# Other row capacities and another order for the ranked experts of a mixture-of-experts stage

## The chip, the cores and the metric

One core of one Trainium2 chip runs the whole kernel. The metric is the time of one execution in microseconds of device time, the median of several runs.

## The reference

The kernel computes two layers of a decoder trunk for 512 prompt tokens and 32 sample tokens, all in float32, width 1024. The attention and recurrence halves are not touched here. What matters is the mixture of experts that ends each layer: every token goes to 2 of 16 experts.

```python
def hier_moe(xn, w_r1, b_r1, w_r2, b_r2, w_gate, w_up, w_down):
    ...
    y = jnp.zeros_like(xt)
    for e in range(N_EXPERTS):
        h = jax.nn.silu(xt @ w_gate[e]) * (xt @ w_up[e])
        y = y + (h * gates[:, e:e + 1]) @ w_down[e]
    return y.reshape(b, t, d)
```

The gates are zero for all but two experts of the token's best group of four. Each of the three matrices of an expert is 1024 x 512 or 512 x 1024, 2 MB.

## The kernel before

Each layer projects, runs attention and the recurrence, projects back, and then routes. The experts' token rows are gathered into one array of rows, in which each expert owns a stretch of fixed capacity (`CAPS`): experts 0 and 1 own 96 rows each, and the other 14 are ranked by their token count at run time and take the capacities of `RANK_CAPS` by rank, laid out in the order of `ORDER`. The array is cut into `TILES` tiles of 128 rows, and TensorE runs for each tile gate and up, the transposes of the next tile's rows, the previous tile's down and the transpose of this tile's hidden values. A tile that spans several experts is cut into row parts of 32, 64 or 128 rows, each with its own expert's weights (`tile_parts`). The 48 weight matrices of a layer stream through seven slots of 2 MB; a slot is loaded again when the last tile that uses its matrix is done (`weight_plan`, `last_use`). An expert with more tokens than its capacity gets further tiles of 64 rows in a loop at run time (`extra_tiles`).

```python
def tile_parts(t):
    cuts = [(j, max(BASES[j] - P * t, 0), min(BASES[j + 1] - P * t, P)) for j in range(NE)]
    cuts = [(j, lo, hi) for j, lo, hi in cuts if lo < hi]
    width = min(min(hi - lo for _, lo, hi in cuts), P)
    return [(j, a, a + width) for j, lo, hi in cuts for a in range(lo, hi, width)]
...
            def gate_up(l, t):
...
                parts = tile_parts(t)
                for k, what in enumerate(("gate", "up")):
...
                    for c in range(DC):
                        for e, a, z in parts:
                            x = mm(bank[2 + k][a:z, :], xeT[T_ % 2][:, c, a:z], weights((what, l, e), DC)[:, c, :], start=(c == 0), stop=(c == DC - 1))
```

Of the kernel before, what the change touches and what calls it, by code (L numbers as in the profile page):

```python
# [38 lines left out]
XCAP = 64  # L39
FIXED = 2  # L40
RANKS = NE - FIXED
ORDER = (7, 1, 2, 3, 8, 9, 10, 0, 4, 5, 6, 11, 12, 13)
RANK_CAPS = (160, 128) + (96,) * 5 + (64,) * 7
CAPS = (96,) * FIXED + tuple(RANK_CAPS[r] for r in ORDER)
BASES = tuple(sum(CAPS[:j]) for j in range(NE + 1))
YROWS = BASES[NE]
# [36 lines left out]
def constants():  # L83
# [3 lines left out]
    for i in range(PT):  # L87
# [20 lines left out]
        "tie": np.broadcast_to(NE - 1.0 - np.arange(FIXED, NE)[None, :], (P, RANKS)),  # L108
        "ranked": np.broadcast_to(np.array([[BASES[FIXED + ORDER.index(r)] for r in range(RANKS)] + list(RANK_CAPS)]), (P, 2 * RANKS)),
        "tile_rows": np.broadcast_to(P * np.arange(TILES + 1)[None, :], (P, TILES + 1)),  # L110
# [66 lines left out]
def build(nc, t_in, t_out):  # L177
# [4 lines left out]
    with ctx:  # L182
# [365 lines left out]
        def _(sp):  # L548
            with nc.allow_non_contiguous_dma(reason="small parameter columns"):
# [10 lines left out]
                def load_w(n):  # L560
# [9 lines left out]
                    elif j >= FIXED:  # L570
                        sp.wait_ge(order_ok, l + 1)
                        r = ORDER[j - FIXED]
                        e = sp.value_load(ordi[0:1, r:r + 1], min_val=0, max_val=NE - 1)
# [1585 lines left out]
```

How the kernel before makes its waits and increments, by code:

```python
        def extra_tiles(eng, ready, body):  # L525
            eng.wait_ge(rk_ok, ready)
            n = eng.value_load(nxi[0:1, 0:1], min_val=0, max_val=MAXX)
            with eng.If(0 < n):
                with eng.Fori(0, MAXX) as t:
                    with eng.If(t < n):
                        body(t)
                        eng.sem_inc(passed, 1)
# [5 lines left out]
        def wwait(eng, key):  # L540
            slot, n = where[key]
            eng.wait_ge(wl[slot], 16 * n)
# [4 lines left out]
        @block.sync  # L547
# [12 lines left out]
                def load_w(n):  # L560
                    what, l, j, slot = plan[n]
                    cnt = where[(what, l, j)][1]
                    if cnt > 1:
                        before = next(k for k, v in where.items() if v == (slot, cnt - 1))
                        sp.wait_ge(*last_use(before))
                    if what == "in":
                        src = t_in["w_in"][l, :, SPLITS[j] * WB:(SPLITS[j] + 1) * WB]
                    elif what == "out":
                        src = t_in["w_o"][l, :, j * WB:(j + 1) * WB]
                    elif j >= FIXED:
                        sp.wait_ge(order_ok, l + 1)
                        r = ORDER[j - FIXED]
                        e = sp.value_load(ordi[0:1, r:r + 1], min_val=0, max_val=NE - 1)
                        src = t_in["w_" + what][l, bass.ds(e, 1)].rearrange("o k n -> (o k) n")
# [24 lines left out]
                for n in range(1, 4):  # L599
                    load_w(n)
                sp.wait_ge(par, 16 * NPAR)
                per = len(plan) // L
```

## Time and profile before

| | |
|---|---|
| time, median of 3 | 1731.19 us (1730.22 to 1732.85) |
| the profiled execution | 1731.19 us, span 1729.0 us |
| PE busy | 1480.3 us (86%) |
| DVE busy | 642.3 us (37%) |
| ACT busy | 268.9 us (16%) |
| POOL busy | 156.9 us (9%) |
| HBM | 401.70 MB read, 31.59 MB written, 251 GB/s over the span |

Line L1060 is the gate and up matmul, L1084 the down matmul, L1045 the transpose of the gathered rows, L1069 that of the hidden values, L1207 the gate and up matmul of the overflow loop. The expert stage of the first layer lies at about 575 to 845 us of the span, that of the second at about 1420 to 1695 us. Busy times of the matmuls of several parts of a tile overlap, so the length of a stretch says more than the sum of its matmuls.

### The profile page before, as it was taken

The numbers are of one execution on the slowest core, as the hardware profiler recorded it, in microseconds if no ns is written. First come the engines' busy times: TensorE is split into PE (matmuls) and PEld (weight loads), VectorE is DVE, ScalarE is ACT, GpSimd is POOL, SyncE is SP. The second block draws the span as 40 slices with busy tenths as digits, with TensorE's granted clock in tenths as the row PEclk, the third lists the DMA queues.
The fourth block names the chain that finished last, engine by engine and source line by source line (L and its number), as shares of the span: only waits on it lengthen the run. The fifth ranks groups of instructions, "written<-read, shape, count | busy, mean of one in ns | idle before, by whom it ended". The sixth has DMA issues, their size and how long they took to land. (4 is left out here: it accounts for less than half of the span.)

```text
span 1729.0 us, 30440 instructions
## 1 busy us (share of the span) xinstructions
PE 1480.3 (86%) x12246; PEld 805.1 (47%) x12246; DVE 642.3 (37%) x1494; ACT 268.9 (16%) x586; POOL 156.9 (9%) x214
## 2 busy tenths in 40 slices
PE   6999997666899999998599999956688989999980
PEld 3448774344645433433244677734564453433330
DVE  2223666674512500000242157677743243000004
ACT  2012331102101010101111133210120110100112
POOL 1010000122100000000200000003211000000002
PEclk9999998788989999999799999978888989999995
DMA  8431128799970699999752211587999219999985
GB/s 234 187 139 53 50 74 287 255 343 336 310 281 28 235 394 411 411 411 410 287 186 82 77 49 50 179 301 281 374 321 349 96 42 396 408 411 411 411 331 179
DMA packets 171775, 435.29 MB, mean 252 GB/s; under 512 B 23857, under 2 KB 23858, under 8 KB 171634
## 3 DMA queue, kind: packets, MB, share of 16 engines
q1 hardware_dynamic: 155650, 377.10, 58.7%
q0 software_dynamic: 15984, 56.24, 8.7%
q8 instruction: 98, 1.61, 0.4%
q14 instruction: 43, 0.35, 0.1%
HBM read 401.70 MB, written 31.59 MB: 251 GB/s over the span
## 5 line engine op out<-in xcount | busy, mean ns | idle before, releaser
L1060 PE MATMUL bank<-wslots,heads 128*32 128x512 f32 (+2 forms) x1024 | 238.6, 594 | 10.8 <-DMA wslots<-in_w_up 5.3
L758 PE MATMUL bank<-xT,wslots 128*128 128x272 f32 x1024 | 242.4, 393 | 1.5 <-ACT heads L1333 0.8
L758 PEld LDWEIGHTS bank<-xT,wslots 128*128 128x128 f32 x1024 | 191.4, 190 | 42.2 <-issue 4.9
L1060 PE MATMUL bank<-hgrn,heads 128*32 128x512 f32 (+2 forms) x640 | 186.5, 599 | 2.8 <-DMA wslots<-in_w_up 2.8
L712 PE MATMUL bank<-wslots,xT 128*128 128x512 f32 x384 | 173.8, 607 | 6.4 <-DMA wslots<-in_w_in 4.7
L1972 DVE TENSOR_TENSOR temps<-temps,bank 128x512 f32<-128x512 f32 x22 | 15.1, 688 | 424.1 <-PE bank L1060 424.1
L1653 DVE STREAM_TRANSPOSE wslots<-wslots 128x1024 f32<-128x1024 f32 x128 | 153.1, 1225 | 0.8
L1060 PEld LDWEIGHTS bank<-wslots,heads 128*32 128x32 f32 (+2 forms) x1024 | 74.8, 127 | 105.2 <-issue 100.6
L1011 PE MATMUL bank<-wslots,xT 128*128 128x512 f32 x256 | 116.4, 616 | 6.2 <-DMA wslots<-in_w_o 4.3
L712 PEld LDWEIGHTS bank<-wslots,xT 128*128 128x128 f32 x384 | 72.7, 194 | 95.1 <-issue 90.1
L1084 PE MATMUL bank<-wslots,temps 128*64 128x512 f32 (+2 forms) x384 | 113.0, 594 | 0.0
L816 PE MATMUL bank<-wslots,smalls 32*32 32x512 f32 x2048 | 84.8, 695 | 24.3 <-DVE wslots L1653 24.3
L1060 PEld LDWEIGHTS bank<-hgrn,heads 128*32 128x32 f32 (+2 forms) x640 | 56.7, 126 | 79.2 <-issue 79.2
L1011 PEld LDWEIGHTS bank<-wslots,xT 128*128 128x128 f32 x256 | 50.1, 198 | 69.9 <-issue 67.7
L859 PE MATMUL bank<-wslots,heads 128*32 128x128 f32 x1472 | 55.0, 293 | 27.4 <-DMA wslots<-in_cache_v 23.3
L1084 PE MATMUL bank<-xT,temps 128*32 128x512 f32 (+2 forms) x224 | 70.6, 594 | 0.0
L816 PEld LDWEIGHTS bank<-wslots,smalls 32*32 32x32 f32 x2048 | 37.9, 112 | 59.1 <-issue 25.7
L2039 POOL TENSOR_TENSOR hgrn<-hgrn 128x256 f32<-128x256 f32 (+1 forms) x56 | 45.6, 814 | 161.7 <-PE bank L975 103.3
L1084 PE MATMUL bank<-hgrn,temps 128*32 128x512 f32 (+1 forms) x288 | 56.6, 594 | 1.8 <-DMA hgrn<-in_w_down 1.0
L859 PEld LDWEIGHTS bank<-wslots,heads 128*32 128x32 f32 x1472 | 42.3, 117 | 33.9 <-DMA wslots<-in_cache_v 27.1
L2044 POOL DMA_DIRECT2D y_scratch<-heads x22 | 12.6, 573 | 483.9 <-ACT heads L1413 483.9
L692 PE MATMUL bank<-cst,temps 128*128 128x128 f32 (+1 forms) x160 | 24.0, 298 | 37.3 <-DVE temps L1458 29.1
(318 smaller groups left out, 1649.9 us busy)
## 6 DMA issues: line engine op xcount, KB each, us to landing
wslots<-in_cache_k SPq DMA_DIRECT2D x256, 256.0 KB, 4.2
wslots<-in_cache_v SPq DMA_DIRECT2D x184, 256.0 KB, 4.6
wslots<-in_w_gate SPq DMA_DIRECT2D x20, 2048.0 KB, 14.4
wslots<-in_w_up SPq DMA_DIRECT2D x20, 2048.0 KB, 16.7
wslots<-in_w_down SPq DMA_DIRECT2D x16, 2048.0 KB, 17.8
wslots<-in_w_in SPq DMA_DIRECT2D x14, 2048.0 KB, 9.9
hgrn<-in_w_up SPq DMA_DIRECT2D x10, 2048.0 KB, 16.1
hgrn<-in_w_gate SPq DMA_DIRECT2D x10, 2048.0 KB, 16.8
```

What stands on the lines that cost most here:

```text
L692: x = tr(bank[j][:, c * P:c * P + r], xn[i % 2][0:r, k * P:(k + 1) * P], ident[0:r, 0:r])
L712: x = mm(bank[2 + m % 2][:, :], xT[:, c, tok(i)], w[:, c, :], start=(c == 0), stop=(c == DC - 1))
L758: x = mm(bank[6 + g % 2][:, 0:HALF], w[:, c, h * P:(h + 1) * P], xT[:, c, half * HALF:(half + 1) * HALF], start=(c == 0), stop=(c == DC - 1))
L816: x = mm(bank[SCORE_BANKS[a]][32 * h:32 * h + 32, :], qp[r, q0:q0 + 32], kring[r, u:z + 1:z - u, :, c0:c0 + 32], start=(i == 0 and d == 0) ...
L859: x = mm(bank[5][32 * h:32 * h + 32, i * HD:(i + 1) * HD], ptq[:, 4 * q + j, 32 * h:32 * h + 32], vquad[V_HOME[v]][:, j, h, :], start=Fals ...
L1011: x = mm(bank[2 + s][:, :], oT[:, c, tok(i)], w[:, c, :], start=(c == 0), stop=(c == DC - 1))
L1060: x = mm(bank[2 + k][a:z, :], xeT[T_ % 2][:, c, a:z], weights((what, l, e), DC)[:, c, :], start=(c == 0), stop=(c == DC - 1))
L1084: x = mm(bank[5 + n][a:z, :], hT[T_ % 2][:, c, a:z], weights(("down", l, e), 4)[:, c, n * WB:(n + 1) * WB], start=(c == 0), stop=(c == 3))
L1653: tell(V.transpose(two, two), kt_ok)
L1972: link(V.tensor_tensor(hgt, silu[T_ % 2], bank[3][:, :], ALU.mult), hg_ok)
L2039: link(G.tensor_tensor(k[:, :, 0, :], k[:, :, 0, :], f[:, :, 1, 0:1].to_broadcast([P, j, b]), ALU.mult), hK)
L2044: G.dma_start(y_d[t * P:(t + 1) * P, :], yt[T_ % 2]).then_inc(y_st[T_ % 2], 16)
```

## The change

Two tables change. The capacities by rank get a second 128, seven instead of five 96, and four instead of seven 64; the order in which the ranks are laid out changes with them. `TILES`, the sum of the capacities divided by 128, goes from 1408 / 128 = 11 to 1536 / 128 = 12; the plan of the slots and the bases follow from the tables.

```diff
@@ -39,8 +39,8 @@
 XCAP = 64
 FIXED = 2
 RANKS = NE - FIXED
-ORDER = (7, 1, 2, 3, 8, 9, 10, 0, 4, 5, 6, 11, 12, 13)
-RANK_CAPS = (160, 128) + (96,) * 5 + (64,) * 7
+ORDER = (10, 1, 3, 4, 11, 0, 9, 5, 6, 12, 2, 7, 8, 13)
+RANK_CAPS = (160, 128, 128) + (96,) * 7 + (64,) * 4
 CAPS = (96,) * FIXED + tuple(RANK_CAPS[r] for r in ORDER)
 BASES = tuple(sum(CAPS[:j]) for j in range(NE + 1))
 YROWS = BASES[NE]
```

## Rows read from the trace of the kernel before

**Rows 1.** Engines in both expert stages (clock, DMA share, GB/s last); TensorE's waits, layer 1.

```profile
575.00:845.00 270.00, 258.26 (x1502) 98.83 (x1501) 33.03 (x75) 25.82 (x44) 16.91 (x22) 0.99 0.98 391
1420.00:1695.00 275.00, 256.26 (x1488) 97.08 (x1486) 32.48 (x72) 25.82 (x44) 18.97 (x25) 0.98 0.96 381
...
PE bank L1060 <- DMA wslots<-in_w_up: 3.9, 2, 2.7
PE bank L1060 <- DMA hgrn<-in_w_gate: 2.1, 1, 2.1
```

**Rows 2.** The chain of waits, layer 1: start, us, what.

```profile
1467.56 13.73 PE bank L1060 x32
1482.24 7.02 PE bank L1084 x32
1489.84 13.87 PE bank L1060 x128
```

**Rows 3.** The query for the overflow loop's gate and up line.

```profile
nothing on L1207; most used: ['L816', 'L859', 'L1060', 'L966', 'L758', 'L1084', 'L617', 'L712', 'L1011', 'L1045', 'L692', 'L719', 'L788', 'L1025', 'L769', 'L969', 'L989', 'L573', 'L578', 'L1069', 'L743', 'L779', 'L1363', 'L612', 'L1653']
```

## The prediction

> In each layer's expert stage the change acts on TensorE, and TensorE sets its length. Over the stage's stretches of the two layers PE is busy 258.26 of 270 us and 256.26 of 275 us at a granted clock of 0.99 and 0.98, although the DMA engines are nearly full as well (391 and 381 GB/s) [rows 1].
>
> The new capacities add up to 1536 rows instead of 1408, so each layer runs 12 tiles of 128 rows instead of 11. A tile costs the same whether one expert has it or four parts share it. In the chain the gate and up matmuls take 13.73 us for a tile of one part and 13.87 us for one of four, down 7.02 us, and with the transposes a tile takes 22.3 us, from the gate of one (1467.56) to the gate of the next (1489.84) [rows 2]. All this is on TensorE's queue and so on the path: 2 x 22.3 = 44.6 us added.
>
> Nothing is removed in exchange. The overflow loop executed nothing before [rows 3], and every rank's capacity stays or grows, so there was no overflow tile to save. The weights stay 48 loads per layer. The end of a layer (stores, gather, sum) keeps its length.
>
> What may come back are TensorE's waits for weights, 3.9 and 2.1 us and two more of about 1 us, 8 us in layer 1 [rows 1]; layer 0 has about as much. The same transfers now have 22 us more, and the new order asks for at most one new pair of experts in every third tile. But seven slots serve the stage, and a tile shared by two experts holds most of them, so part of the waits stays. I take 4 us per layer as returned: 44.6 - 8 = 37 us, 1768 us.
>
> The strongest way to a time that is not slower: if the weight stream, at 411 GB/s in the middle of the stage, really set the pace, the added tile would fit into it and the time would stay at about 1731 us; the small waits speak against it.
>
> I predict 1768 us, range 1758 to 1778. Chances: faster 0.01, within 0.2% 0.02, slower 0.97.

## The result and the profile after

The changed kernel takes 1763.24 us (median of 4, 1760.59 to 1765.03) against 1732.02 us (median of 4, 1730.22 to 1734.84): a ratio of 1.0183, 95% interval 1.0163 to 1.0203. It is slower by 31.2 us. The profiled execution took 1765.03 us, span 1763.4 us.

The page after: the busy times of the engines.

```profile
span 1763.4 us, 31110 instructions
PE 1523.3 (86%) x12558; PEld 821.5 (47%) x12558; DVE 646.4 (37%) x1500; ACT 273.3 (15%) x594; POOL 158.6 (9%) x218
HBM read 402.75 MB, written 32.64 MB: 247 GB/s over the span
```

TensorE is busy 43 us more and keeps its share of 86%. The weights are the same bytes; the extra megabyte in each direction is rows of the added tiles.

The list of TensorE's waits in the expert stage of layer 1 after, 1425 to 1720 us (engine, tile and line, releaser: us in total, times, longest), to be read beside [rows 1]:

```profile
PE bank L1060 <- DMA hgrn<-in_w_up: 2.0, 1, 2.0
PE bank L1060 <- DVE heads L1847: 1.9, 2, 1.1
...
PE bank L1084 <- ACT temps L1416: 0.7, 1, 0.7
```

Before, four entries named a weight load, 8.1 us together; one of 2.0 us is left.

The waits before had a second cost, TensorE's clock. The first matmul of the last tile before, layer 1, with the wait ahead of it in brackets, and then the stretches of one microsecond behind it (the last three columns are granted clock, DMA share and GB/s):

```profile
1652.13 0.81 PE L1060 MATMUL bank<-xT,heads 128*64 128x512 f32 x1 [2.08 <-DMA hgrn<-in_w_gate]
```

```profile
1652.00:1653.00 1.00, 0.87 (x4) 0.49 (x6) 0.00 (x0) 0.00 (x0) 0.00 (x0) 0.71 1.00 401
1653.00:1654.00 1.00, 1.00 (x5) 0.33 (x3) 0.00 (x0) 0.00 (x0) 0.00 (x0) 0.50 1.01 401
1654.00:1655.00 1.00, 1.00 (x4) 0.30 (x2) 0.00 (x0) 0.00 (x0) 0.00 (x0) 0.50 1.03 418
1655.00:1656.00 1.00, 1.00 (x5) 0.31 (x3) 0.00 (x0) 0.00 (x0) 0.00 (x0) 0.58 1.04 426
```

Behind that wait of 2.08 us the clock falls to its lower level, 1.2 instead of 2.4 GHz. Over these four stretches that costs 0.29 + 0.50 + 0.50 + 0.42 = 1.7 us. Layer 0 loses the same 1.7 us in its last tile. After the change the clock stays at the upper level through both stages; the stage of layer 1:

```profile
1446.80:1712.00 265.20, 261.76 (x1592) 98.87 (x1592) 31.29 (x65) 26.87 (x46) 15.28 (x21) 1.00 0.97 385
```

The chain of waits after, layer 1 (start, us, what), the same places as [rows 2]:

```profile
1485.87 13.74 PE bank L1060 x32
...
1500.56 7.02 PE bank L1084 x32
...
1508.16 13.87 PE bank L1060 x128
```

From gate to gate it is again 1508.16 - 1485.87 = 22.3 us, so a tile costs what it did; there is one more of them in each layer. The overflow loop's line has no instruction after either.

TensorE's timeline gives each stage's length, from its first gate matmul to the start of its last down. The second layer, before and then after:

```profile
1428.49 7.07 PE L1060 MATMUL bank<-wslots,heads 128*32 128x512 f32 x64 [1.10 <-DVE heads L1847]
...
1679.10 7.09 PE L1084 MATMUL bank<-hgrn,temps 128*64 128x512 f32 x32 [0.99 <-DMA hgrn<-in_w_down]
```

```profile
1446.81 3.64 PE L1060 MATMUL bank<-wslots,heads 128*32 128x512 f32 x32 [1.10 <-DVE heads L1847]
...
1712.05 7.09 PE L1084 MATMUL bank<-wslots,temps 128*64 128x512 f32 x32 [0.69 <-ACT temps L1416]
```

That is 250.6 us before and 265.2 us after. Read the same way in every kernel of this study (us; the rest is the span less both stages):

| kernel | tiles | stage, layer 0 | stage, layer 1 | rest of the span |
|---|---|---|---|---|
| before | 11 | 250.3 | 250.6 | 1228.1 |
| changed | 12 | 264.9 | 265.2 | 1233.3 |
| new capacities, old order | 12 | 271.3 | 271.4 | 1231.2 |
| new order, old capacities | 11 | 267.3 | 268.0 | 1226.1 |
| before, half the weight bytes in layer 1 | 11 | 250.1 | 240.8 | 1240.0 |
| changed, half the weight bytes in layer 1 | 12 | 265.1 | 263.0 | 1224.3 |
| before, stand-in matmuls ahead of tile 8 | 11 | 270.9 | 270.4 | 1234.7 |
| before, stand-in matmuls ahead of the last down | 11 | 274.9 | 274.7 | 1229.7 |

Twice in the table two kernels run the same code in a stage, and its length repeats within 0.2 us (250.3 and 250.1; 264.9 and 265.1). The rest of the span runs the same work in all eight but for the few steps that handle the rows of a further tile, and it differs by 15.7 us between single executions. The longest and the shortest rest belong to the two kernels with half of the bytes; ahead of the first stage, where both run the same work, they take 593.4 us at a mean granted clock of 0.90 and 580.1 us at 0.92, so 13.3 of the 15.7 us lie in code that the change doesn't touch, and they go with the clock. So the stages are compared by their lengths, and the change adds 2 x 14.6 = 29.2 us in them; the other 2 us of the 31.2 are within what the rest of the span varies.

### The profile page after: what moved, and what is told of

The parts are those of the page before. It is cut to its first block and busy times, and to the rows that moved or that the text cites. A ratio compares the mean times of both kernels' runs of the same rounds, so it can differ in the third digit from the quotient of the medians.

```text
span 1763.4 us, 31110 instructions
## 1 busy us (share of the span) xinstructions
PE 1523.3 (86%) x12558; PEld 821.5 (47%) x12558; DVE 646.4 (37%) x1500; ACT 273.3 (15%) x594; POOL 158.6 (9%) x218
## 5 line engine op out<-in xcount | busy, mean ns | idle before, releaser
L1060 PE MATMUL bank<-wslots,heads 128*32 128x512 f32 (+2 forms) x1088 | 266.1, 593 | 7.5 <-DMA hgrn<-in_w_up 3.8
L1060 PE MATMUL bank<-hgrn,heads 128*32 128x512 f32 (+2 forms) x704 | 182.8, 593 | 0.0
L1084 PE MATMUL bank<-wslots,temps 128*32 128x512 f32 (+2 forms) x544 | 141.3, 594 | 1.4 <-ACT temps L1416 1.4
L1060 PEld LDWEIGHTS bank<-wslots,heads 128*32 128x32 f32 (+2 forms) x1088 | 85.6, 127 | 116.8 <-issue 112.0
L1084 PEld LDWEIGHTS bank<-wslots,temps 128*32 128x32 f32 (+2 forms) x544 | 43.6, 129 | 48.3 <-issue 45.7
L1084 PE MATMUL bank<-xT,temps 128*32 128x512 f32 (+1 forms) x192 | 56.6, 594 | 0.0
```

Of the source, the lines that this page charges most:

```text
L1084: x = mm(bank[5 + n][a:z, :], hT[T_ % 2][:, c, a:z], weights(("down", l, e), 4)[:, c, n * WB:(n + 1) * WB], start=(c == 0), stop=(c == 3))
```

## The experiments

### New capacities with the old order

```diff
-RANK_CAPS = (160, 128) + (96,) * 5 + (64,) * 7
+RANK_CAPS = (160, 128, 128) + (96,) * 7 + (64,) * 4
```

> The new capacities with the old order of the ranks: 12 tiles per layer. Theory (a tile of 22.4 us of TensorE time is added per layer, and about 8 us of waits for weights are given back because the same 48 loads have longer): the order matters little, each expert stage is 265 us long from its first gate to its last down as in the changed kernel, against 250.5 before, and the whole takes 1757 to 1768 us. Rival (the new order is what gives the waits back or costs time elsewhere): with the old order the waits of 8 to 10 us per layer stay, the stage takes about 273 us and the whole about 1777 us.

Measured: 1775.50 us, ratio 1.0241 (1.0218 to 1.0264). The stages are 271.3 and 271.4 us, and the tile periods in between are 22.3 to 22.6 us except at the end. TensorE's timeline there:

```profile
1692.98 0.61 PE L1060 MATMUL bank<-xT,heads 128*64 128x512 f32 x1 [1.14 <-DMA hgrn<-in_w_gate]
...
1704.40 8.63 PE L1060 MATMUL bank<-wslots,heads 128*64 128x512 f32 x32 [4.33 <-DMA wslots<-in_w_up]
```

The theory as it stood falls here: the added tile with the old order costs 271.4 - 250.6 = 20.8 us of the stage, so only 1.5 of its 22.3 us come back. The waits in the middle of the stage (tiles 5 and 8, counted from 0) are gone, but those of the last tile stay. The rival was nearer: the order does matter, by 6.3 us per layer between this kernel and the changed one. Nearly all of it lies in the last tile: from its gate to its down this kernel takes 28.2 us in layer 1 and the changed one 22.2 us. The wait of 4.33 us is one part of these 6.0 us. The other is the clock: the up matmuls behind the wait take 8.63 us where 7.09 us are usual, at this granted clock:

```profile
1704.00:1708.00 4.00, 3.60 (x10) 1.27 (x12) 0.00 (x0) 0.00 (x0) 0.00 (x0) 0.57 1.03 410
```

The DMA queue's view says what the last tile waits for. First this kernel, then the changed one (start of the issue, us, what; the seven slots lie in the buffers wslots, hgrn and xT):

```profile
1670.64 0.37 SPq L578 DMA_DIRECT2D xT<-in_w_gate  x1
1677.01 0.37 SPq L578 DMA_DIRECT2D hgrn<-in_w_gate  x1
1678.22 6.14 SPq L578 DMA_DIRECT2D wslots<-in_w_up  x2
```

```profile
1636.32 4.08 SPq L578 DMA_DIRECT2D wslots<-in_w_gate  x1
1643.28 2.89 SPq L578 DMA_DIRECT2D wslots<-in_w_up  x1
1650.69 0.68 SPq L578 DMA_DIRECT2D hgrn<-in_w_up  x1
...
1665.54 0.37 SPq L578 DMA_DIRECT2D wslots<-in_w_gate  x1
1666.76 4.04 SPq L578 DMA_DIRECT2D xT<-in_w_up  x1
```

With the old order the last tile (128 rows) is shared by experts 14 and 15, and neither has been used before: two gates and two ups are issued in 14 us, behind other loads. The chain of waits ends on the last up, first in this kernel and then in the kernel before, which has the same last tile:

```profile
1683.87 20.39 DMA wslots<-in_w_up
...
1704.40 8.63 PE bank L1060 x32
```

```profile
1642.08 21.34 DMA wslots<-in_w_up
...
1663.56 7.09 PE bank L1060 x32
```

By the plan of the slots this load takes the slot that the up of the tile just ahead frees (its matmuls end at 1683.12 in this kernel). From there TensorE would reach the last up after one set of transposes, a down, a second set of transposes and a gate, about 16 us (an estimate from the same chain: 1.2 + 7.0 + 0.6 + 7.0), while the load needs 20.4 us to land. A load of 2.1 MB at 411 GB/s is 5.1 us of traffic (an estimate), so these 20.4 us are about the time of four loads, those in line ahead of it and itself. So this wait is built into the order, however much time lies ahead of it. In the changed kernel the same load takes the slot that the down of tile 8 frees, well ahead of the up of tile 10 (its issue ends at 1670.8, and its matmuls begin 26 us later), and the last tile waits for no weight. With the new order expert 14 already has rows in the tile before. The one pair that still waits there is 13 and 14 in the last tile but one, and the last tile needs only expert 15 anew.

### New order with the old capacities

```diff
-ORDER = (7, 1, 2, 3, 8, 9, 10, 0, 4, 5, 6, 11, 12, 13)
+ORDER = (10, 1, 3, 4, 11, 0, 9, 5, 6, 12, 2, 7, 8, 13)
```

> The new order of the ranks with the old capacities: 11 tiles per layer. One tile then spans three experts, and five loads get their slot only two steps of TensorE's queue before their matrix is used, where before and in the change it is at least three. Theory (the tile count sets the length): no added tile, but more waits for weights than before, so 1735 to 1760 us, with those waits at tiles 6 to 9. Rival (the order itself helps the weight stream): waits below the 8 us per layer of before, and a time below 1731 us.

Measured: 1768.44 us, ratio 1.0209 (1.0183 to 1.0235), above the range that the theory gave. With 11 tiles it is as slow as the change with 12. TensorE's waits, layer 1:

```profile
PE bank L1060 <- DMA xT<-in_w_up: 12.8, 2, 9.8
PE bank L1060 <- DMA wslots<-in_w_up: 4.2, 1, 4.2
PE bank L1060 <- DMA wslots<-in_w_gate: 2.4, 1, 2.4
```

So 19.4 us of waits for weights stand where the kernel before had 8.1. The order is good only for the capacities that it comes with: with the old ones two tiles (6 and 8), not one as expected, span three experts each, whose six matrices of gate and up have to pass through seven slots. The distance to the next gate is 29.3 and 35.5 us there, against 22.3 to 22.6 us undisturbed. The clock adds to it. It is at its lower level for about 20 us of this stage, around three of the waits; the first two:

```profile
1581.00:1589.00 8.00, 5.92 (x32) 1.74 (x36) 0.00 (x0) 0.00 (x0) 0.00 (x0) 0.57 1.02 415
1636.00:1647.00 11.00, 6.33 (x36) 1.79 (x40) 0.00 (x0) 0.00 (x0) 0.00 (x0) 0.53 1.03 412
```

### Half of the weight bytes in layer 1, in both kernels

```diff
+                        some = slice(0, 2 if l == 1 else DC // 2)
-                        sp.dma_start(wslot(slot).rearrange("p (c u n) -> p c (u n)", c=DC // 2, u=2),
-                                     src.rearrange("(c p u) n -> p c (u n)", p=P, u=2)).then_inc(wl[slot], 16)
+                        sp.dma_start(wslot(slot).rearrange("p (c u n) -> p c (u n)", c=DC // 2, u=2)[:, some],
+                                     src.rearrange("(c p u) n -> p c (u n)", p=P, u=2)[:, some]).then_inc(wl[slot], 16)
```

and the same for down. Layer 0 is untouched, so layer 1 routes the same tokens.

> The kernel before, with half of each expert weight matrix of layer 1 left unloaded (the matmuls run in full, on what lies in the slot). Theory: the periods of the tiles of layer 1 beyond 22.4 us (9.9 us in all before) were waits for weights, so they go: the stage is 250.6 - 9.9 = 240.7 us from its first gate to its last down, and the whole takes 1719 to 1724 us. Rival (TensorE's pace is set by something else in the stage, and the weights are no limit): the stage keeps its 250 us. Rival (the weight stream is the pace): it shrinks by far more than 10 us.

> The changed kernel, with half of each expert weight matrix of layer 1 left unloaded (the matmuls run in full, on what lies in the slot). Theory: only about 2 us of waits for weights were left, so the stage of layer 1 goes from 265.2 to about 263 us, 22.4 us more than that of the kernel before with half loads: a tile's full price, where with full loads the two differ by 14.6 us. Rival (the price of the tile is itself 15 us and nothing was given back): the two stages with half loads still differ by about 15 us.

Measured in the stage of layer 1: 240.8 us for the kernel before and 263.0 us for the changed one, both as the theory has it (240.7 and about 263). They differ by 22.2 us, the full price of a tile, where with full loads they differ by 14.6. The whole kernels took 1725.71 us (ratio 0.9949, 0.9931 to 0.9968) and 1762.93 us (1.0182, 1.0150 to 1.0214); the first is above the expected 1719 to 1724. Its profiled execution, at 1733.08 us the longest of its ten, has the longest rest of the span in the table, 1240.0 us. TensorE's waits in that stage, the kernel before with half loads (its lines stand two further down):

```profile
PE bank L1062 <- DVE heads L1849: 1.9, 2, 1.1
PE bank L1086 <- ACT temps L1418: 0.7, 1, 0.7
```

No wait for a weight load is left. With half loads the clock is at its upper level through this whole stage, in both kernels. So late weights cost the stage before 250.6 - 240.8 = 9.8 us, more than the 8.1 that the list of waits adds up to: 1.7 us are the slower clock behind the wait at the last tile, and with half loads they go with the waits. The two add up to 9.8 us, but not to the tenth by proof, since about 0.7 us of the 8.1 stay with half loads, as the wait for ScalarE (ACT) ahead of the last down. The changed kernel keeps 265.2 - 263.0 = 2.2 us of such cost, and the difference, 7.6 us, is what the change gave back.

### Stand-in matmuls in the kernel before

```diff
+                def stand_in():
+
+                    for c in range(26):
+                        mm(bank[7][:, :], ident, cst[:, 256:256 + WB], start=(c == 0), stop=(c == 25))
...
                 for t in range(TILES):
+                    if t == 8:
+                        stand_in()
                     gate_up(l, t)
```

In the second kernel `stand_in()` stands behind the loop over the tiles instead, ahead of `down(l, TILES - 1)`.

> The kernel before (11 tiles) with 26 more matmuls of 128x512 on constants in each layer, put on TensorE's queue ahead of the gate of tile 8: about 22.3 us of TensorE time at 0.86 us each, with no further rows, gathers, stores or loads. Theory (an added piece of TensorE time costs its length, less the waits for weights behind it that the stream makes up meanwhile): the waits behind it are 1.9 + 2.5 + 4.5 = 8.9 us of the tiles 8 to 10 and the last down; the seven slots let the stream run ahead only so far, so 5 to 9 us of them go, each expert stage is 264 to 268 us from first gate to last down, and the whole takes 1759 to 1767 us. Rival (the return in the changed kernel came from the new order's spread of first uses alone): nothing comes back, the stages take 273 us, the whole 1777 us.

> The same 26 matmuls, put behind the transposes of the last tile and ahead of its down, where hardly a wait for weights follows (1.0 us). Theory: the full price stays, each stage is 250.5 + 22.3 - 1 = 272 us from first gate to last down and the whole takes about 1774 us, 7 to 16 us more than with the same matmuls in the middle. Rival (an added piece of TensorE time costs the same wherever it stands): both kernels take the same time within 3 us.

Measured: 1777.36 us in the middle (ratio 1.0209, 1.0169 to 1.0250) and 1775.68 us at the end (1.0200, 1.0159 to 1.0240). The kernel before, run beside them, took 1739.14 us (median of 7, 1731.94 to 1745.55), so these times are not to be set against the 1732 us above. The chain of waits of the first, layer 1:

```profile
1629.84 22.32 PE bank L1164 x52
1652.16 13.87 PE bank L1060 x128
...
1689.44 19.24 DMA wslots<-in_w_up
1708.82 8.78 PE bank L1060 x32
```

The stand-in costs 22.3 us, as a tile does, and the stages grow by 20.6 and 19.8 us: about 2 us come back, where 5 to 9 were expected. The waits of tiles 8 and 9 go (in layer 1 their periods are 22.6 and 22.6 us, before 24.1 and 24.8). That of the last tile stays and grows: from its gate to its down it takes 28.4 us, before 27.0. Its last up is issued when the up of the tile just ahead frees the slot and lands 19.2 us later, and a pause three tiles earlier doesn't bring that forward. This repeats what the old order with 12 tiles showed, with nothing changed in the plan of the loads: time alone gives back little.

At the end the stages grow by 24.6 and 24.1 us to 274.9 and 274.7, 2 to 3 us more than the 272 us expected, although up to the last gate this kernel takes the same 223.6 us as the kernel before (layer 1). The clock shows where they come from. In layer 1 the last gate waits 1.5 us here and keeps the upper level, where in the kernel before it waited 2.1 us and lost 1.7 us to the lower one. TensorE so reaches the last up earlier and waits longer for it, 4.3 us instead of 2.7, and behind that wait the up matmuls take 9.91 instead of 7.09 us:

```profile
1689.90 9.91 PE bank L1060 x32
```

```profile
1689.90:1699.80 9.90, 9.90 (x34) 3.41 (x36) 0.00 (x0) 0.00 (x0) 0.00 (x0) 0.71 1.03 409
```

What decides whether the clock falls behind a wait is open: after the change a wait of 2.0 us leaves it at 1.00.

The theory had the stand-in at the end 7 to 16 us slower than the one in the middle. The stages differ that way, by 4.0 and 4.3 us, about 8 us in all, but the times of the whole don't (1775.68 against 1777.36 us), as the rival expected; their intervals, about 7 us either way, are too wide to decide it.

## Why the prediction was right in size, and where its sum was wrong

**The cause.** The change makes each layer run 12 tiles of 128 rows instead of 11 while TensorE sets the pace of the expert stage. A tile costs 22.3 us of TensorE time whether its rows are used or not. With half of the weight bytes left out in layer 1, so that no wait for weights was left, the stage took 240.8 us with 11 tiles and 263.0 us with 12: 22.2 us for the tile. With full loads it went from 250.6 to 265.2 us, so 7.6 us of the price were paid by what late weights had cost before and no longer cost: waits of TensorE, and 1.7 us of slower clock behind one of them. Twice 14.6 us are 29.2 of the 31.2 us by which the kernel got slower; the other 2 us are less than what code outside the stages differed by, up to 15.7 us between single executions.

**The added term was right.** The forecast took 2 x 22.3 us from the distance between the gates of two tiles in the chain, and said that a tile costs the same with one expert as with four parts. Both held. The gate and up of a whole tile take 13.74 us and those of one in four parts 13.87 us after the change, too. The Trainium skill, TensorEngine Tiling (Array Packing), section Key Properties, says that the tiles of the divided array work independently and in parallel; the trace agrees: the 128 matmuls of the four parts take 13.87 us, the 32 of an undivided tile 13.74 us.

**Nothing was saved on overflow: right.** The line of the overflow loop has no instruction in either trace.

**The term for the returned waits was mis-sized, and its reason half wrong.** The forecast took 4 us per layer as given back, 8 us in all; 7.7 us came back per layer (22.3 - 14.6), 15.4 in all, nearly twice as much. That the time still fell inside the range, 5 us below the forecast of 1768 us, owes something to the range's width and to the 2 us outside the stages, which went the other way. Two things were missed:

- It counted the cost of late weights before as 8 us, from the list of waits, and put TensorE's clock at nothing, though it quoted a granted clock of 0.98 for the stage of layer 1. With half of the bytes the stage lost 9.8 us. Behind the wait ahead of the last tile the granted clock fell to the lower level of 1.2 GHz (0.50) and cost 1.7 us in each layer; in the changed kernel's stages it was at the upper level throughout. The distance from tile to tile, 22.3 to 22.6 us undisturbed, 24.1 and 24.8 us at the two late tiles near the end and 27.0 us from the last gate to the last down, holds both costs; the list of waits holds one.
- It gave as first reason that the same transfers would have 22 us more. That is the small part: with 12 tiles and the old order only 1.5 us of the tile's price came back in layer 1 (stage 271.4 us), and 22.3 us of stand-in matmuls in the middle of the stage of the old kernel gave back 2 us. The large part is the order, 6.3 us per layer (271.4 - 265.2 = 6.2 and 271.3 - 264.9 = 6.4), and 12.3 us in the medians (1775.50 against 1763.24). In the old order, experts 14 and 15 both first appear in the last tile. The load of its last up gets its slot only when the up of the tile just ahead is done, and needs 20.4 us to land, about 4 us more than TensorE needs to get there; in the new one, expert 14 first appears one tile earlier. The forecast had seen that the new order spreads the first uses, but gave it no price. From the last tile's gate to its down the kernel with 12 tiles and the old order takes 28.2 us in layer 1 and the changed one 22.2 us, so this tile alone makes up 6.0 us: 4.3 us of waiting and 1.5 us of up matmuls slowed behind it (8.63 instead of 7.09 us).

The order by itself was no gain either: put on the old capacities it made two tiles of three experts, 19.4 us of waits for weights and about 20 us at the lower clock in layer 1, and the kernel took 1768.44 us with 11 tiles.

**The strongest case against, a stage paced by the weight stream, did not hold.** The DMA engines did move 411 GB/s in the middle of the stage, and half of the bytes shortened it by 9.8 of 250.6 us only. A stage paced by the stream would have had room for the added tile. It was close, though. The 48 loads of 2.1 MB are at 411 GB/s about 245 us of traffic (an estimate), a little more than the 240.8 us that TensorE needs for 11 tiles when no weight is late, and well under its 263.0 us for 12. In the changed kernel the stream even slackens for a stretch, as each load waits for its slot (a stretch in the middle and one near the end; the last three columns are clock, DMA share and GB/s):

```profile
1558.80:1581.20 22.40, 22.40 (x119) 8.81 (x121) 2.07 (x3) 2.37 (x4) 1.53 (x2) 1.00 0.73 269
1670.80:1693.20 22.40, 20.40 (x124) 8.26 (x118) 2.07 (x3) 2.28 (x4) 0.57 (x1) 1.00 1.03 411
```

The granted clock is 1.00 in both, the upper level of 2.4 GHz.

## What to carry to other kernels

- When work is cut into fixed tiles, price a change of capacity by the whole tiles that it adds on the engine that sets the pace. Padding rows cost as much as used ones, and a capacity that no expert needs buys nothing.
- Where weights stream through a few slots, look at which tiles need several new sets at once, above all the last one. The order of the sets can be worth more than slack: here 6.3 us per layer against about 2 us for 22 us of added time. A load whose slot comes free only one tile ahead of its use stays late however much slack lies before that. The order has to be chosen together with the capacities.
- Before giving back waits in a sum, measure them by the distance between the same points of successive tiles, and read the granted clock behind each wait: here 1.7 of 9.8 us were the clock and stood in no list of waits. Ask for each wait whether its load is late for want of bandwidth in general or because its slot came free late.

## What the runs showed of the hardware beyond what was expected

- The core's DMA engines held 409 to 414 GB/s from HBM to on-chip memory in ten of the eleven stretches of 22.4 us of the stage of layer 1 before (376 in the other) while one core was running. The Trainium skill, DMA: Bandwidth & Descriptors, section Where 436 GB/s comes from, has the HBM side bind such transfers at about 358 GB/s per core, which it works out as half of what two cores share; with one core running the measurement here is above it and decides, and it lies below the 435 GB/s that the same section gives for the ports.
- TensorE's granted clock fell from 2.4 to 1.2 GHz behind a wait of 2.1 us in the kernel before and behind one of 4.3 us with the old order and 12 tiles, and cost 1.7 us each time; it stayed up behind a wait of 2.0 us in the changed kernel. What decides it is open.
- A stage that TensorE paces repeated within 0.2 us in the two pairs of traces that can be compared, while the rest of the kernel differed by up to 15.7 us between traces. A change of 1 us in such a stage can be read from its length in one trace, where the time of the whole would not show it.
